# Packed two-pass attention scores, a moved projection, and matmul groups between the third branch's scores

## The chip, the core and the metric

The kernel runs on one core of a Trainium2 chip. The metric is the device time of one execution in microseconds (us); each version is run several times and the median is compared. A profiled execution, taken on its own, records every instruction of the engines: PE (TensorE, matmuls; its weight loads are listed as PEld), DVE (VectorE), ACT (ScalarE), POOL (GpSimd) and SP (which here issues the loads of weights).

## What is computed

A trunk of two layers on one sequence of 512 tokens by 1024 features. Each layer adds to its input the sum of three gated branches, and then a layer of retrieved experts. The three branches read column groups of one input projection: a recurrent branch (RG-LRU), forgetting attention (16 heads of 64) and an mLSTM (8 heads of 128). The change is in the second branch above all.

```python
def forgetting_attention(q, k, v, f_logit):
...
    qh = q.astype(f32).transpose(0, 2, 1, 3) * (d ** -0.5)
...
    c = jnp.cumsum(jax.nn.log_sigmoid(f_logit.astype(f32)), axis=1).transpose(0, 2, 1)
...
        s = jnp.einsum('bhqd,bhkd->bhqk', qb, kh) + cb[..., :, None] - c[:, :, None, :]
        s = jnp.where(kpos[None, :] <= qpos[:, None], s, -jnp.inf)
        return jnp.einsum('bhqk,bhkd->bhqd', jax.nn.softmax(s, axis=-1), vh)
...
def token_mixer(xn, w_in, ...):
    lru_in, fox_qkv, fox_f, ml_qkv, ml_if, ml_o, gate_in = split_columns(xn @ w_in)
    ya = rg_lru(causal_depthwise_conv(lru_in, conv_w, conv_b), wa, ba, wx, bx, lam)
    yb = forgetting_attention(...)
    yc = mlstm_mixer(...)
    merged = g[:, :, 0] * (ya @ w_br_lru) + g[:, :, 1] * (yb @ w_br_fox) + g[:, :, 2] * (yc @ w_br_mlstm)
    return merged @ w_out
...
        x = x + token_mixer(rms_norm(x, norm1_w[l]), ...)
        x = x + peer_ffn(rms_norm(x, norm2_w[l]), ...)
```

The term `cb` of the query's own row drops out of the softmax, so the kernel only needs `- c` of the key, by head.

## The kernel before

**Dense rounds.** All projections run as rounds. A round is four slots, a slot is 24 one-pass (fp32r) matmuls of 128x128 by 512 columns: the high part of the weights with the high and the low part of the activations, and the low part of the weights with the high one. SP streams each slot's 512 KB into a ring, a round ahead; POOL splits a slot's weights into high and low part (lines 873 and 876, one instruction each). Each engine follows its own list of work, written out by hand; semaphores join them. PSUM banks 0 to 3 take the four slots of a round, banks 4 to 7 the work beside them.

**Order of rounds in a layer** (`ROUNDS`): LRU, FZ (query and key of heads 0 to 3), FV (values), MA (merge of the recurrent branch), the transposes COLS, four attention rounds, MV, MB (merge of the attention), MO, four MQ rounds beside the mLSTM, MC, OUT, and then the queries and the experts. Slots 1 and 2 of a merge round project the gate; its third and fourth multiply the branch's output, in MA `y_hi_lru` and `y_lo` (written on lines 1529 and 2161), and the third waits for them.

**An attention round** i (heads 4i to 4i+3) has 16 units, four token blocks per head; unit u works on t = u % 4, with (t+1)*128 columns of scores. Its order on PE comes from `fox_steps`: S(u) score, T(u-2) transposes of the probabilities, V(u-3) values, Y output transposes, and C once a head. After each S, T and V stand two dense matmuls of the round FQ i (which projects the next heads) or, for i = 3, of MV. A score is one plain fp32 matmul (line 1180) with a query whose other head is zeroed by `q_scale`. C (line 1169) spreads the decay sums of a head over the partitions: two matmuls of `sel` and `row_parts` into bank 7, an ACT copy to `cb` (line 1654). DVE subtracts `cb` from the score into `sc` in SBUF (line 2253), adds the mask to the diagonal block (2257), takes the maximum (2259); ACT takes the exponential from SBUF (1679), copies the transposes (1658) and the outputs (1662). Queries and keys have two buffers, filled by ACT in `fox_query_key`. DVE also runs a block transpose of a weight tile (`turn_single`) in each quarter of a round, whose load and store SP issues, and the low part of the outputs at the round's end.

**An MQ round** i has two pairs of mLSTM heads. `scores_of(i, 0)` and `scores_of(i, 1)` put eight plain fp32 scores (line 1237) one after the other into banks 4 and 5, which DVE empties by weighing them with the decay (line 2321); the dense matmuls of the next round follow in groups of six. POOL makes the selection rows `sel` of the round (`gate_rows`, line 929) and splits weights.

## Time and profile before

| | us |
|---|---|
| median of three runs | 4436.26 |
| lowest and highest run | 4434.22, 4437.05 |
| the profiled execution | 4428.86 |
| its span (first to last instruction) | 4427.1 |
| PE busy in the span | 4278.4 |
| the stages from 58.0 to 244.5 us (LRU to COLS, layer 0) | 186.5 |
| the four attention rounds, layer 0 | 205.5 |

The profile gives, for each engine, the time in which it was busy; matmuls are pipelined, so a start says more than a duration. "x2" is a group of two matmuls of the same form. In brackets stands the idle time of the engine ahead of an instruction and what ended it. The clock is the one that the throttle granted to PE, as a share of full speed.

### The profile page before, as it was taken

How to read it: one execution, taken by the hardware profiler on the slowest of the kernel's cores; microseconds unless marked ns; L12 is line 12 of the kernel's file. 1: busy time of each engine (PE TensorE's matmuls, PEld its weight loads, DVE VectorE, ACT ScalarE, POOL GpSimd, SP SyncE). 2: the span in 40 equal slices, each digit the busy share in tenths (PEclk: the TensorE clock that was granted, in tenths of full speed). 3: DMA queues.
4: the chain of work that ended last, by engine and by line, in shares of the span. 5: the costliest groups of instructions: out<-in, count | busy, mean ns of one | idle time of the engine just before them, and what ended most of it. 6: DMA issues, size and time to landing. Idle time of an engine off the chain costs nothing.

```text
span 4427.1 us, 74587 instructions
## 1 busy us (share of the span) xinstructions
PE 4278.4 (97%) x21290; PEld 3665.3 (83%) x21290; DVE 3092.1 (70%) x5263; ACT 1800.0 (41%) x3318; POOL 2817.6 (64%) x1633
## 2 busy tenths in 40 slices
PE   8999999999999999999999999999999999999998
PEld 6777876779999998788777778767899999978887
DVE  6666435647788667898866664366487887678988
ACT  4145123124576663333331550231245766533333
POOL 6843764765577666676668438647655776756665
PEclk9999999999999999999999999999999999999999
DMA  3233844734599999999822339448246999989997
GB/s 108 91 105 105 261 149 137 230 99 138 198 352 348 314 302 308 346 354 348 294 82 90 110 96 290 133 133 245 78 143 208 350 359 305 316 300 346 351 349 273
DMA packets 494913, 1011.86 MB, mean 229 GB/s; under 512 B 51536, under 2 KB 320464, under 8 KB 491856
## 3 DMA queue, kind: packets, MB, share of 16 engines
q1 hardware_dynamic: 420656, 739.77, 51.7%
q0 software_dynamic: 73728, 268.47, 17.0%
q8 instruction: 74, 1.21, 0.1%
q14 instruction: 167, 1.37, 0.1%
q10 hardware_dynamic: 288, 1.05, 0.1%
HBM read 846.57 MB, written 162.53 MB: 228 GB/s over the span
## 4 chain that ended last, share of the span: by engine, by line
PE 84%; DMA 4%; DVE 3%; ACT 3%; issue 3%; POOL 2%; SPq 1%; DVEq 0%; ACTq 0%; POOLq 0%
PE bank L1367 13%; PE bank L1424 7%; PE bank L1419 7%; PE pair L1020 7%; PE bank L1429 7%; PE bank L1371 6%; PE bank L1020 6%; PE pair L1022 4%; PE bank L1398 3%; PE bank L1046 3%; PE bank L1022 3%; PE pair L1046 2%; PE bank L1087 2%; PE pair L1087 2%; DMA ring<-u_tab 2%
## 5 line engine op out<-in xcount | busy, mean ns | idle before, releaser
L873 POOL TENSOR_TENSOR w_hi<-ring,ones 128x1024 fp32r<-128x1024 f32 x272 | 540.6, 1988 | 702.4 <-PE bank L1046 238.8
L1367 PE MATMUL bank<-xT,w_hi 128*128 128x384 f32 x2048 | 710.1, 347 | 5.4 <-ACT w_hi L1846 3.4
L876 POOL TENSOR_TENSOR w_lo<-ring,w_hi 128x1024 fp32r<-128x1024 f32 x272 | 692.9, 2548 | 21.4
L1367 PE MATMUL bank<-xl_peer,w_hi 128*128 128x384 f32 x2048 | 689.5, 337 | 0.0
L860 POOL TENSOR_TENSOR w_lo<-ring,w_hi 128x1024 fp32r<-128x1024 f32 x192 | 462.9, 2412 | 306.8 <-ACT w_hi L1846 305.8
L867 POOL TENSOR_TENSOR cl<-att,ch 128x384 fp32r<-128x384 f32 x256 | 376.5, 1471 | 327.4 <-ACT ch L1921 315.5
L1852 ACT CAST w_hi<-ring 128x1024 fp32r<-128x1024 f32 x252 | 265.4, 1053 | 665.8 <-PE bank L1429 465.3
L2724 DVE TENSOR_TENSOR w_lo<-ring,w_hi 128x1024 fp32r<-128x1024 f32 x252 | 342.2, 1358 | 121.5 <-ACT w_hi L1852 119.7
L1419 PE MATMUL bank<-w_hi,ch 128*128 128x512 f32 x1524 | 389.4, 391 | 12.6 <-ACT ch L1921 12.6
L1371 PE MATMUL bank<-xT,w_lo 128*128 128x384 f32 x2048 | 396.9, 334 | 0.0
L1367 PEld LDWEIGHTS bank<-xT,w_hi 128*128 128x128 f32 x2048 | 388.7, 190 | 6.8 <-issue 3.8
L1424 PE MATMUL bank<-w_hi,cl 128*128 128x512 f32 x1524 | 390.7, 392 | 0.1
L1367 PEld LDWEIGHTS bank<-xl_peer,w_hi 128*128 128x128 f32 x2048 | 388.6, 190 | 0.0
L1429 PE MATMUL bank<-w_lo,ch 128*128 128x512 f32 x1524 | 387.1, 389 | 0.0
L1371 PEld LDWEIGHTS bank<-xT,w_lo 128*128 128x128 f32 x2048 | 358.6, 188 | 0.2
L1419 PEld LDWEIGHTS bank<-w_hi,ch 128*128 128x128 f32 x1524 | 285.4, 188 | 76.7 <-ACT w_hi L1852 16.3
L2660 DVE TENSOR_TENSOR qk<-bank,iota_k 128x512 f32<-128x512 f32 x384 | 246.7, 684 | 145.4 <-PE bank L1398 144.8
L1846 ACT CAST w_hi<-ring 128x1024 fp32r<-128x1024 f32 x192 | 201.7, 1051 | 355.9 <-PE bank L1371 225.5
L1424 PEld LDWEIGHTS bank<-w_hi,cl 128*128 128x128 f32 x1524 | 286.1, 189 | 65.8 <-POOL cl L867 6.9
L1429 PEld LDWEIGHTS bank<-w_lo,ch 128*128 128x128 f32 x1524 | 286.4, 188 | 59.8
L1878 ACT ACTIVATE qk<-qk,floor 128x128 f32<-128x128 f32 x768 | 244.4, 401 | 0.0
L1020 PE MATMUL bank<-xT,w_hi 128*128 128x512 f32 x576 | 226.2, 393 | 6.8 <-POOL w_lo L876 4.0
(404 smaller groups left out, 9416.1 us busy)
## 6 DMA issues: line engine op xcount, KB each, us to landing
ring<-v_tab SPq DMA_DIRECT2D x252, 512.0 KB, 7.0
ring<-w_stream SPq DMA_DIRECT2D x240, 512.0 KB, 3.8
g_spill<-gst SPq DMA_DIRECT2D x240, 192.0 KB, 4.6
vg<-w_spill SPq DMA_DIRECT2D x64, 704.0 KB, 10.2
att<-u_tab SPq DMA_DIRECT2D x320, 128.0 KB, 4.6
u_turned<-att SPq DMA_DIRECT2D x80, 512.0 KB, 5.6
ring<-u_tab SPq DMA_DIRECT2D x256, 128.0 KB, 3.6
ring<-u_turned SPq DMA_DIRECT2D x64, 512.0 KB, 5.6
```

The costliest lines, as they stand in the source:

```text
L860: nc.gpsimd.tensor_tensor(w_lo[s % 2][:, :], src[:, :], w_hi[s % 2][:, :].bitcast(F32), ALU.subtract)\
L867: nc.gpsimd.tensor_tensor(cl[s % 2][:, :], cf[s % 2], ch[s % 2][:, :].bitcast(F32), ALU.subtract)\
L873: nc.gpsimd.tensor_tensor(w_hi[b][:, 0:n], src, ones[:, 0:1].to_broadcast([P, n]), ALU.mult)\
L876: nc.gpsimd.tensor_tensor(w_lo[b][:, 0:n], src, w_hi[b][:, 0:n].bitcast(F32), ALU.subtract)\
L1020: nc.tensor.matmul(out, w(c)[part], x(c)[0], start=(c == 0 and part == 0), stop=False)
L1022: mm = nc.tensor.matmul(out, w(c)[0], x(c)[1], start=False, stop=(c == KC - 1))
L1367: nc.tensor.matmul(out, w_hi[s % 2][:, c * P:(c + 1) * P], dense_parts(c)[part], start=(c == 0 and part == 0), stop=False)
L1371: mm = nc.tensor.matmul(out, w_lo[s % 2][:, c * P:(c + 1) * P], dense_parts(c)[0], start=False, stop=(c == KC - 1))
L1419: nc.tensor.matmul(bank[acc[2 * t + h]][:, :], ch[s % 2][:, cols[t]], w_hi[s % 2][:, halves[h]], start=start, stop=False)
L1424: nc.tensor.matmul(bank[acc[2 * t + h]][:, :], cl[s % 2][:, cols[t]], w_hi[s % 2][:, halves[h]], start=False, stop=False)
L1429: mm = nc.tensor.matmul(bank[acc[2 * t + h]][:, :], ch[s % 2][:, cols[t]], w_lo[s % 2][:, halves[h]], start=False, stop=stop)
L2724: V.tensor_tensor(w_lo[s % 2][:, :], value_rows[min(i, 1)][s], w_hi[s % 2][:, :].bitcast(F32), ALU.subtract)\
```

## The change

- **Scores.** Query and key become packed tiles `fox_q`, `fox_k` of [128, 2, 512] fp32r, one pair of tiles for each of four heads, with a single buffer. They hold high and low parts of the head's 64 features; the other half of the second part holds a one-hot column of the head in the query (from `of_head`) and the negated decay sums in the key. A score is two one-pass matmuls over them, and the sums come with it. C, `cb`, `sc` and `prob_ready` go: DVE adds the mask in place in PSUM, takes the maximum from PSUM, and ACT's exponential reads PSUM and then frees the bank.
- **Order.** T stands before S, scores 0 and 1 of the next round stand at the end of a round (of the first, before FZ's last slot).
- **Parts.** ACT writes the high parts (`fox_query_high`, `fox_key_high`) and, once a layer, the sums (`fox_sums`); DVE writes the low parts (`fox_query_low`, `fox_key_low`) at units 3, 4, 10 to 13 and at the round's end, and takes `low_part` of y to unit 2 of the next round; POOL writes the head columns (`heads_of`) ahead of the splits that it then still has to do.
- **FZ** moves behind MA, also in SP's stream; `gate_products(1)` moves between two slots of FV. On ACT the values' copies move ahead of `decay_tanh(1)`, and one merge gate ahead of `lru_high(1)`.
- **Third branch.** The eight scores of an MQ round come in four blocks of two with a dense group of six after each; POOL splits slots 0 and 1 ahead of the selection rows of the round.

The core of the diff ("..." for what is left out):

```diff
-ROUNDS = dict(LRU=2, FZ=1, FV=2, MA=4, FQ=3, MV=2, MB=4, MO=2, MQ=4, MC=4, OUT=2, WQ=4, UE=NCHUNK // 4, VE=NCHUNK // 4)
+ROUNDS = dict(LRU=2, FV=2, MA=4, FZ=1, FQ=3, MV=2, MB=4, MO=2, MQ=4, MC=4, OUT=2, WQ=4, UE=NCHUNK // 4, VE=NCHUNK // 4)
...
-def fox_steps():
...
-    seq = [("C", 0)]
...
+def fox_steps(more):
...
+    seq = []
+    for k in range(2, 16 + 3):
+        if k < 18:
+            seq.append(("T", k - 2))
         if k < 16:
             seq.append(("S", k))
-        if k % 4 == 2 and k < 13:
-            seq.append(("C", k // 4 + 1))
-        if 2 <= k < 18:
-            seq.append(("T", k - 2))
+        if k > 16 and more:
+            seq.append(("S", k - 1))
         if k >= 3:
             seq.append(("V", k - 3))
             if (k - 3) % 8 == 7:
...
-        fox_q = [[[fox_proj[z][:, 2 * pp, :], fox_second[z][:, pp, :]] for pp in range(2)] for z in range(2)]
-        fox_k = [[fox_proj[z][:, 2 * pp + 1, :] for pp in range(2)] for z in range(2)]
...
+        fox_q = [[fox_tiles("fox_q00", qk_at), fox_tiles("fox_q01", qk_at + 8 * SEQ)],
+                 [fox_tiles("fox_q10", att_at + 4 * 3072), fox_tiles("fox_q11", att_at + 4 * 4608)]]
+        fox_k = [[fox_tiles("fox_k00", fox_more_at), fox_tiles("fox_k01", att_at)],
+                 [fox_tiles("fox_k10", att_at + 4 * 6656), fox_tiles("fox_k11", att_at + 4 * 5632)]]
+        half = lambda hp: slice(64 * hp, 64 * hp + 64)
...
+                def heads_of(i, pp, ph, j, s):
...
+                    for hp in range(2):
+                        other = half(1 - hp)
+                        nc.gpsimd.tensor_copy(fox_q[pp][hp][other, 1, :],
+                                                    dcol(of_head, 4 * i + (2 * pp + hp))[other, :].to_broadcast([64, SEQ]))\
+                            .then_inc(sel_ready.sem, 1)
...
                 split_rounds(L, "FV")
                 split_rounds(L, "MA")
+                split_round(L, "FZ", 0, (0,))
+                pool.wait_ge(lru_done.sem, lru_done.at(L, "LRU", 1, 1))
+                stand(pool)
+                heads_of(0, 0, "FZ", 0, 0)
+                split_round(L, "FZ", 0, (1, 2))
+                pool.wait_ge(proj_done, slots_done(L, "MA", 3, 4))
+                stand(pool)
+                heads_of(0, 1, "FZ", 0, 2)
+                split_round(L, "FZ", 0, (3,))
                 with pool.Fori(0, 3) as i:
-                    split_round(L, "FQ", i)
-                    pool.wait_ge(filled[7].sem, filled[7].at(L, "FQ", i, LAST_C + 1))
+                    split_round(L, "FQ", i, range(3))
+                    pool.wait_ge(filled[5].sem, filled[5].at(L, "FQ", i, 4))
                     stand(pool)
-                    forget_rows(i + 1)
+                    heads_of(i + 1, 0, "FQ", i, 2)
+                    split_round(L, "FQ", i, (3,))
+                    pool.wait_ge(filled[5].sem, filled[5].at(L, "FQ", i, 8))
+                    stand(pool)
+                    heads_of(i + 1, 1, "FQ", i, 3)
...
                 for i in range(1, 4):
+                    split_round(L, "MQ", i, (0, 1))
...
                     gate_rows(i)
-                    split_round(L, "MQ", i)
+                    split_round(L, "MQ", i, (2, 3))
...
-                for i in range(2):
-                    project_tokens(L, "FV", i, of_tile(xT), xl_of_tile)
+                project_tokens(L, "FV", 0, of_tile(xT), xl_of_tile, lambda: gate_products(1))
+                project_tokens(L, "FV", 1, of_tile(xT), xl_of_tile)
                 merge(L, "MA", y_hi_lru, ("LRU", 0, 2))
...
+                    t, h, b = u % 4, u // 4, 4 + u % 2
+                    pp, hp = h // 2, h % 2
+                    if u in (0, 8):
+                        for s in (2 * pp, 2 * pp + 1):
+                            pe.wait_ge(drained_sem[s], drnd(L, *fox_round(i)) + 2)
+                        pe.wait_ge(sel_ready.sem, sel_ready.at(L, "FQ", i, 2 * pp + 2))
+                    fill_wait(b, L, "FQ", i, u // 2)
+                    for a in range(2):
+                        mm = nc.tensor.matmul(bank[b][:, 0:(t + 1) * P], fox_q[pp][hp][:, a, t * P:(t + 1) * P],
+                                              fox_k[pp][hp][:, a, 0:(t + 1) * P], start=(a == 0), stop=(a == 1))
+                    mm.then_inc(filled[b].sem, 1)
...
+                for s in range(4):
+                    if s == 3:
+                        fox_scores(0, 0)
+                        fox_scores(0, 1)
+                    project(L, "FZ", 0, s, x_parts(xl_mix))
...
-                            fill_wait(7, L, "FQ", i, n7)
-                            for part in range(2):
-                                mm = nc.tensor.matmul(bank[7][:, :], sel[:, u, :], row_parts[:, part, :],
-                                                      start=(part == 0), stop=(part == 1))
-                            mm.then_inc(filled[7].sem, 1)
...
-                            nc.tensor.matmul(bank[b][:, 0:(t + 1) * P], fox_q[i % 2][pp][hp][:, t * P:(t + 1) * P],
-                                             fox_k[i % 2][pp][:, 0:(t + 1) * P], start=True, stop=True)\
...
+                        if kind == "S":
+                            fox_scores(i + u // 16, u % 16)
                         elif kind == "T":
-                            pe.wait_ge(prob_ready.sem, prob_ready.at(L, "FQ", i, u + 1))
+                            fill_wait(4 + u % 2, L, "FQ", i, u // 2 + 1)
                             fill_wait(6, L, "FQ", i, n6)
...
+                def scores_of(i, p, blocks):
...
+                    for s in blocks:
...
-                        share = [4, 2, 2, 2, 2, 2, 2]
+                        share = [1, 1, 1, 1, 2, 2, 2, 2, 2, 2]
...
                         beside = project_beside(L, "MC", 0, x_parts(xl_mix), 6, range(2))
-                        share = [4, 1, 1, 1, 1, 0, 0]
...
-                    scores_of(i, 0)
-                    scores_of(i, 1)
-                    dense()
+                    for p in range(2):
+                        for blocks in ((0, 1), (2, 3)):
+                            scores_of(i, p, blocks)
+                            dense()
...
+                def fox_query_high(i, s, hp):
...
+                    nc.scalar.activation(fox_q[s // 2][hp][half(hp), :, :],
+                                         bank[s][half(hp), :].unsqueeze(1).to_broadcast([64, 2, SEQ]),
+                                         ACT.Copy, scale=FOX_D ** -0.5).then_inc(fox_high[s].sem, 1)
...
+                def fox_key_high(i, s, hp):
...
+                    nc.scalar.copy(fox_k[s // 2][hp][half(hp), 0, :], bank[s][half(hp), :]).then_inc(fox_high[s].sem, 1)
...
+                def fox_sums(pp, hp):
...
+                    for part in range(2):
+                        at = 64 - 64 * hp + 32 * part
+                        nc.scalar.activation(fox_k[pp][hp][at:at + 32, 1, :], row_parts[0:32, part, :].bitcast(F32),
+                                             ACT.Copy, scale=-1.0)
...
-                for s in range(2):
-                    fox_query_key(0, s)
...
-                for s in range(2, 4):
-                    fox_query_key(0, s)
+                values(L, "FV", 0)
                 decay_tanh(1)
                 decay_exp(1)
                 decay_root(1)
-                values(L, "FV", 0)
+                values(L, "FV", 1)
+                gate(L, "MA", 0, 0, 0)
                 lru_high(L, 1)
-                values(L, "FV", 1)
-                for j in range(2):
-                    gate(L, "MA", 0, 0, j)
+                gate(L, "MA", 0, 0, 1)
...
+                act.wait_ge(rows_ready.sem, rows_ready.at(L, "G", 0, 3))
+                act.wait_ge(proj_done, slots_done(L, "MA", 3, 4))
+                stand(act)
+                for pp, hp in ((0, 0), (0, 1), (1, 1)):
+                    fox_sums(pp, hp)
...
+                for hp in range(2):
+                    fox_query_high(0, 0, hp)
+                for j in range(2):
+                    act.wait_ge(drained_sem[2 + j], drnd(L, "MA", 3) + 2)
+                stand(act)
+                fox_sums(1, 0)
+                for hp in range(2):
+                    fox_key_high(0, 1, hp)
+                for hp in range(2):
+                    fox_query_high(0, 2, hp)
...
+                def fox_exp(i, e):
...
+                    act.wait_ge(srow_ready.sem, srow_ready.at(L, "FQ", i, e + 1))
+                    nc.scalar.activation(pr[:, e % 2, 0:n], bank[4 + e % 2][:, 0:n], ACT.Exp,
+                                         bias=nmax[:, e:e + 1], accum_out=rsum[:, e:e + 1])\
+                        .then_inc(drained_sem[4 + e % 2], 1)
...
-                            act.wait_ge(filled[7].sem, filled[7].at(L, "FQ", i, n7 + 1))
-                            nc.scalar.copy(cb[:, u % 2, :], bank[7][:, :]).then_inc(drained_sem[7], 1)
...
                             nc.scalar.copy(pT[:, u % 2, 0:n], bank[6][:, 0:n]).then_inc(drained_sem[6], 1)
+                            if u in (0, 1):
+                                fox_key_high(i, 3, u)
+                            if i < 3 and u in (7, 8):
+                                fox_query_high(i + 1, 0, u - 7)
+                            if i < 3 and u in (9, 10):
+                                fox_key_high(i + 1, 1, u - 9)
+                            if i < 3 and u in (14, 15):
+                                fox_query_high(i + 1, 2, u - 14)
...
-                            nc.scalar.activation(pr[:, e % 2, 0:ne], sc[:, e % 2, 0:ne], ACT.Exp,
-                                                 bias=nmax[:, e:e + 1], accum_out=rsum[:, e:e + 1])\
...
-                        if i < 3 and dense and beside % 12 == 1 and beside > 1:
-                            fox_query_key(i + 1, beside // 12 - 1)
+                        if todo and (kind == "V" or (kind == "S" and u == 2)):
+                            fox_exp(*todo.pop(0))
...
+                def fox_query_low(i, s, hp):
...
+                    fox_high_wait(i, s, hp)
+                    q = fox_q[s // 2][hp]
+                    ins = V.scalar_tensor_tensor(out=q[half(1 - hp), 0, :], in0=bank[s][half(hp), :], scalar=FOX_D ** -0.5,
+                                                 in1=q[half(hp), 0, :].bitcast(F32), op0=ALU.mult, op1=ALU.subtract)
+                    if hp:
+                        ins.then_inc(drained_sem[s], 1)
...
+                def fox_key_low(i, s, hp):
...
+                    k = fox_k[s // 2][hp]
+                    V.tensor_copy(k[half(1 - hp), 0, :], bank[s][half(hp), :])
+                    ins = V.tensor_tensor(k[half(hp), 1, :], bank[s][half(hp), :], k[half(hp), 0, :].bitcast(F32), ALU.subtract)
+                    if hp:
+                        ins.then_inc(drained_sem[s], 1)
...
-                            V.tensor_tensor(sc[:, u % 2, 0:n], bank[b][:, 0:n], cb[:, h % 2, 0:n], ALU.subtract)\
-                                .then_inc(drained_sem[b], 1)
...
-                            diag = sc[:, u % 2, n - P:n]
+                            diag = bank[b][:, n - P:n]
                             c.step(V.tensor_tensor(diag, diag, mask_q[:, :], ALU.add))
                             c.wait()
-                            V.tensor_reduce(nmax[:, u:u + 1], sc[:, u % 2, 0:n], AX.X, ALU.max, negate=True)\
+                            V.tensor_reduce(nmax[:, u:u + 1], bank[b][:, 0:n], AX.X, ALU.max, negate=True)\
                                 .then_inc(srow_ready.sem, 1)
...
-                            dve.wait_ge(prob_ready.sem, prob_ready.at(L, "FQ", i, u))
+                            b = 4 + (u - 1) % 2
+                            dve.wait_ge(drained_sem[b], drained[b].at(L, "FQ", i, (u - 1) // 2 + 1))
                             V.reciprocal(rinv[:, u - 1:u], rsum[:, u - 1:u]).then_inc(rinv_ready.sem, 1)
+                        if u == 2 and not first:
+                            low_part(L, "FQ", i - 1, y_lo, yT, y_hi, 2)
+                        if u in (3, 4):
+                            fox_key_low(i, 3, u - 3)
+                        if u in (10, 11) and not last:
+                            fox_query_low(i + 1, 0, u - 10)
+                        if u in (12, 13) and not last:
+                            fox_key_low(i + 1, 1, u - 12)
                         if u % 4 == 3 and (u > 3 and not last or u == 3 and not first):
                             turn_single(L, "FQ", i if u > 3 else i - 1, u // 4 - 1 if u > 3 else 3)
-                    low_part(L, "FQ", i, y_lo, yT, y_hi, 2)
+                    if not last:
+                        for hp in range(2):
+                            fox_query_low(i + 1, 2, hp)
...
+                for hp in range(2):
+                    fox_query_low(0, 2, hp)
...
+                low_part(L, "FQ", 3, y_lo, yT, y_hi, 2)
...
```

## Rows read from the trace of the kernel before

**Rows 1.** The page's first part: busy us, share of the span, number of instructions.
```profile
PE 4278.4 (97%) x21290; PEld 3665.3 (83%) x21290; DVE 3092.1 (70%) x5263; ACT 1800.0 (41%) x3318; POOL 2817.6 (64%) x1633
```

**Rows 2.** The page's fourth part: the chain that ended last, by engine.
```profile
PE 84%; DMA 4%; DVE 3%; ACT 3%; issue 3%; POOL 2%; SPq 1%; DVEq 0%; ACTq 0%; POOLq 0%
```

**Rows 3.** Windows: length, busy PE, PEld, DVE, ACT, POOL, clock, DMA share, GB/s.
```profile
244.50:450.00 205.50, 195.78 (x1061) 152.62 (x1060) 132.85 (x272) 111.00 (x307) 73.07 (x36) 0.99 0.35 103
295.50:346.10 50.60, 48.59 (x264) 37.82 (x264) 34.42 (x69) 28.71 (x79) 18.53 (x10) 1.00 0.42 126
```

**Rows 4.** PE's timeline, a head of the second round: start, length, line, out<-in, count.
```profile
304.11 0.38 PE L1180 MATMUL bank<-qk,att 128*128 128x128 f32 x2
...
304.80 0.49 PE L1187 MATMUL bank<-ident,att 128*128 128x128 f32 x3
...
310.55 0.62 PE L1169 MATMUL bank<-row_parts,sel 128*128 128x512 f32 x2
311.02 0.27 PE L1187 MATMUL bank<-ident,att 128*128 128x128 f32 x1
...
311.36 0.39 PE L1046 MATMUL bank<-xT,w_lo 128*128 128x512 f32 x1
311.85 1.10 PE L1195 MATMUL bank<-vg,att 128*128 128x64 f32 x8
312.76 0.48 PE L1046 MATMUL bank<-xT,w_hi 128*128 128x512 f32 x1
...
313.31 1.02 PE L1180 MATMUL bank<-qk,att 128*128 128x512 f32 x2
...
314.63 0.38 PE L1187 MATMUL bank<-ident,att 128*128 128x128 f32 x2
...
316.00 0.39 PE L1180 MATMUL bank<-qk 128*128 128x128 f32 x2
```

**Rows 5.** PE's timeline at the seam of two rounds; idle before and its releaser.
```profile
300.78 0.33 PE L1187 MATMUL bank<-ident,att 128*128 128x128 f32 x1 [1.12 <-ACT att L1679]
```

**Rows 6.** Timeline of PE and of POOL at a seam of the mLSTM stage.
```profile
670.87 1.67 PE L1237 MATMUL bank<-qk 128*128 128x512 f32 x4
...
677.54 0.48 PE L1046 MATMUL bank<-xT,w_hi 128*128 128x512 f32 x1
...
671.90 1.89 POOL L873 TENSOR_TENSOR w_hi<-ring,ones 128x1024 fp32r<-128x1024 f32 x1
673.88 2.35 POOL L876 TENSOR_TENSOR w_lo<-ring,w_hi 128x1024 fp32r<-128x1024 f32 x1
```

**Rows 7.** PE's timeline, plain stretches: MA's third slot, and 384 columns among the experts.
```profile
167.78 0.39 PE L1020 MATMUL pair<-y_hi_lru,w_hi 128*128 128x512 f32 x1
...
168.69 0.39 PE L1020 MATMUL pair<-y_hi_lru,w_hi 128*128 128x512 f32 x1
...
1501.36 0.33 PE L1367 MATMUL bank<-xT,w_hi 128*128 128x384 f32 x1
...
1501.71 0.51 PE L1371 MATMUL bank<-xT,w_lo 128*128 128x384 f32 x2
```

**Rows 8.** Groups by line and form, DVE, second round: count, busy us, mean ns, idle before.
```profile
L2257 DVE TENSOR_TENSOR att<-att,mask_q 128x128 f32<-128x128 f32 x16 | 12.4, 772 | 0.5
...
L2259 DVE TENSOR_REDUCE floor<-att 128x1 f32<-128x512 f32 x4 | 2.7, 686 | 0.3 <-DVE att L2257 0.2
L2253 DVE TENSOR_TENSOR att<-bank,att 128x512 f32<-128x512 f32 x4 | 2.7, 682 | 1.7 <-PE bank L1180 1.7
...
L2253 DVE TENSOR_TENSOR att<-bank,att 128x128 f32<-128x128 f32 x4 | 1.1, 262 | 0.0
```

**Rows 9.** The same view, ACT.
```profile
L1679 ACT ACTIVATE att<-att,floor 128x512 f32<-128x512 f32 x4 | 2.9, 724 | 1.1 <-DVE floor L2259 0.8
```

**Rows 10.** Timeline of ACT and of DVE at the recurrent branch's end.
```profile
134.89 1.94 ACT L1529 CAST y_hi_lru<-big 128x2048 fp32r<-128x2048 f32 x1
...
136.86 3.72 DVE L2161 TENSOR_TENSOR y_lo<-big,y_hi_lru 128x2048 fp32r<-128x2048 f32 x1 [2.59 <-ACT y_hi_lru L1529]
```

144 lines of the change are left out of this document (56 added, 88 removed).

## The prediction

> **What bounds the kernel now.** I read the page's busy line first: PE is busy for 97% of the span [rows 1]. Then the chain of work that ended last: 84% of it is PE [rows 2]. So an edit pays only by what it takes from PE's order of work or from PE's waits; time on the other engines counts only where PE ends up waiting for it. Next the stretch of the four forgetting-attention rounds of layer 0 by window [rows 3]: 205.5 us, of which the second round has 50.6 (layer 1 runs the same loop). Last, PE's own lines in one head of the second round [rows 4], at the seam between two rounds [rows 5], and at a seam of the mLSTM stage [rows 6].
>
> In rows 4 the reader is to see starts, not durations, since matmuls overlap. A pair of dense one-pass (fp32r) matmuls of 512 columns costs 0.455 us, because four take 0.91 in a plain stretch [rows 7]. From score to transpose with one dense pair between them is 0.69 us at 128 columns and 1.32 at 512, so a plain fp32 score costs 0.235 and 0.865; 256 and 384 columns lie on the line between, 0.445 and 0.655. A head's four scores: 2.20 us. The spreading of the decay sums ("C") takes 0.47, and the values matmul behind it starts 0.49 after the last dense matmul instead of 0.23, since bank 7 has to be emptied first: 0.26. One head from score to score: 11.89.
>
> **Part 1, scores packed.** Each plain score becomes two one-pass matmuls over the same columns; C, its copy and its subtraction go. At 512 columns two cost 0.455, at 384 two cost 0.35 (1501.36 to 1501.71 in rows 7). Narrower one-pass matmuls are in no row. From below no 128-column stationary is shown faster than 0.114 (eight pieces in 0.91, the values row in rows 4), so 0.23 for a pair at either width; from above, twice the plain price, 0.89 at 256 and 0.47 at 128. I take 0.23 at 256, nearest to the 384 rows of the same kind, and 0.47 at 128, nearest to the plain row of the same width. Sum 1.505 instead of 2.20: 0.695 less. With C and its wait (0.73) a head comes to 11.89 - 1.425 = 10.465.
>
> The Trainium skill (TensorE: Matmul & The Clock Gate, LDWEIGHTS) prices a stationary load by its columns alone, 107 ns for 128; by that estimate the 128-column pair too would cost about 0.23 and the gain would be 7.7 us larger (0.24 on 32 heads). No run here shows such a matmul, and the sum below does without it.
>
> **Part 2, the seam.** Four heads at 11.89 and some 1.0 for two groups of output transposes (eight at 0.114 and a little) make 48.6 a round; the windows hold 205.5 - 194.2 = 11.3 more per layer, at the seams: C waits for the last output copy, and the first transpose waits 1.12 for the exponential [rows 5], which waits for a mask addition. In the new order two scores of the next round stand before the old round's end, so both waits go. What is late next? VectorE: its low parts of query and key (twelve instructions of 64x512 per round, at 0.68 as the like-sized row in rows 8, some 8 us) replace sixteen subtractions (682 ns at 512 columns, 262 at 128 [rows 8], the widths between on the line: 1.89 a head, 7.6 us). They stand in bunches, at units 2 to 4 with a low part of y and a block transpose that needs a DMA, and at 10 to 13. From a 512-wide score to its transpose PE has five dense pairs and three other groups, about 3.5 us; mask 0.3, maximum 0.69, exponential 0.72 plus its accumulator read [rows 8, 9], and four hand-overs of some 0.1 to 0.2 fill about 2.4. So about 1.1 us of slack, and 1 to 2 us of bunched work may outrun it once per round. I put 1.2 us of new waits on a round, between 0 and 3. A round: 4 x 10.465 + 1.0 + 1.2 = 44.0; four: 176 against 205.5, 29.5 per layer, **59 us** for both.
>
> The mask addition changes sides: it is now in place in PSUM. In rows 8 it averages 772 ns at 128 columns with both sources in SBUF, the subtraction from PSUM of the same width 262, which I take (0.3 above); a reduce that reads PSUM is not shown. The Trainium skill (VectorE: DVE Perf Modes, The TRN2 errata) speaks against the move: 120 fixed cycles from PSUM against 58 from SBUF, 0.065 us for each of 32 instructions, an estimated 2 us of VectorE per round. Rows 8 differ: 682 ns with a PSUM source, 686 without. Either way it is VectorE's time, inside the 0 to 3 above.
>
> Costs at nothing: POOL's head columns (four copies of 64x512 instead of one of 128x512) wait for score 7 or 15. Behind the second pair stands the split for the next round's first dense slot. From score 15 to that slot PE has nine dense pairs (4.1) and about 4.2 of other groups, 8.3; one split takes 4.3 (1.89 and the 2.35 behind it [rows 6]), two copies of 512 columns about 0.9 each by half the first figure, 6 in all. Cover 2 us; if it is gone, PE waits by the excess. ScalarE's high parts (four of 1024 and four of 512 elements per round, for six copies of 512 and four of C) add some 3 us to it and C's copies take 2.3 off: from 28.7 of 50.6 [rows 3] to about 30 of 44.
>
> **Part 3, the first projection moved.** FZ (96 one-pass matmuls, 21.8 us) moves from before FV to behind MA, with the same loads in the stream, and gate products now split FV. Its matmuls cost the same; what it covered is the recurrent branch's chain. Today y_lo is written by 136.86 + 3.72 = 140.6 and MA's third slot, which waits for it, starts at 167.78 [rows 7, 10]: 27.2 of lead. Moved, that slot could start at 146.0, and MA's first slot, at 5.45 a slot, would end at 140.5. But the high copy, at 134.89 today [rows 10], now stands behind a gate that needs that first slot; with 1.2 for the gate it begins at 141.7, and y_lo is written 1.97 + 3.72 later, at 147.4: a stall of 1.4 us. I put 1.5 per layer, between 0 and 4: **+3** (0 to 8). SP only reads its stream in the new order. FZ behind MA has the splits in time: the first slot is split while MA ends, and the head columns take 1.8 a pair.
>
> **Part 4, third-branch scores.** Between score start and first dense matmul lie 677.54 - 670.87 = 6.67 us [rows 6]; eight plain scores cost 2 x 2.20 = 4.40. The 2.27 left I put down to waits for the weighing of banks 4 and 5. In the change a dense group of six (1.36) follows each two scores, longer than one weighing of 512 columns (0.69 by the like-sized row of rows 8) and its hand-over, so the waits are covered; for three more changes between score and dense I allow 0.1 each, an estimate. 2.0 on eight seams: **16 us** (8 to 18). The dense group needs its split: POOL begins it at 671.90 today, behind the selection rows, so it would come at 676.2 [rows 6]; hence its move ahead. The wait for the floors in front of the seam depends on PE's later groups, which keep their places: no gain.
>
> **Sum.** -59 + 3 - 16 = -72. The profiled execution took 4428.86 (span 4427.1), so 4357 for it; it lies 7.4 under the median of the runs, 4436.26, against which I forecast **4364**.
>
> **Rivals.** (a) Narrow one-pass matmuls are no faster than plain ones up to 256 columns: 0.66 more on 32 heads, 21 us, 4385. For it: no row shows one. Against it: 384 columns run at one pass. (b) Waits replace waits: each round loses 3 more at its start, where VectorE's block transpose waits for its load behind the turn, and the next maximum behind that: 24 us, 4388. For it: the single buffer and shorter rounds; against it: 1.1 us of slack. (c) Slower: the score bank is now held until the exponential has read it, so the chain score, mask, maximum, exponential, transpose binds PE in most units. It decides from 0.56 us of excess per unit on average (72 over 128 units); if nine bunched units in 16 are late by 1.3 beyond the slack, that is 94 us, 4458. Against it: ScalarE would be at 30 of 44, VectorE, at 34.4 now [rows 3], no higher than that. (d) It does not do what it says: rounds stay at the pace of something else that I have not seen (POOL's splits late at each seam, dense groups uncovered): 4430.
>
> **How the numbers follow.** Forecast 0.56 (alone 4350 to 4379); (a) 0.16, (b) 0.18, (c) 0.05, (d) 0.05. Best end: scores at 1.265 and no new waits (41.9 a round), 76 us from attention, 18 from part 4, none lost: 4342. Worst end of (a) and (b) together with the LRU stall: about 4414. Leaving 0.1 on each side: 4343 to 4404. A difference under 0.2%, about 9 us, can't be told from none. Faster 0.90, same 0.04, slower 0.06.
>
> **What would show it.** Score pairs 0.455 and 0.35 apart at 512 and 384 columns, and the narrow ones by their starts; round windows near 44; no wait on C; PE's waits in a round named for the exponential or VectorE at units 3 to 5, not at the seam; a PE wait for y_lo of 0 to 4 us at MA's third slot; score stretches of the third branch with a dense group between pairs and no wait above 0.1 there. The prediction is wrong if rounds stay above 48 us, or if the dense groups of part 4 wait for a split.

## The result: 4396.9 us, about half of the gain that was forecast

The changed kernel takes 4396.9 us (median of five runs, 4394.29 to 4412.58) where the kernel before, in the runs that go with them, takes 4434.2. The ratio is 0.9928, with a 95% interval from 0.9913 to 0.9943; measured again beside the last experiments it is 0.9925 (0.9906 to 0.9943). It is faster by about 37 us between the medians, and by 32 us (25 to 39) going by the ratio, which is one of means; the time is in the range (4343 to 4404) but not in the forecast's own part of it (4350 to 4379): 72 us were forecast. Of the rivals (b), 4388, lies nearest.

The page of the changed kernel, first and fourth part, as in [rows 1, 2]:

```profile
PE 4238.2 (96%) x21226; PEld 3662.8 (83%) x21226; DVE 3053.8 (70%) x5231; ACT 1801.8 (41%) x3320; POOL 2831.5 (64%) x1659
...
PE 78%; DMA 6%; DVE 4%; issue 3%; ACT 3%; SPq 3%; POOL 1%; DVEq 0%; another core or an unknown queue 0%; ACTq 0%; POOLq 0%
```

PE is 40 us less busy, but its share of the chain has fallen from 84% to 78%, and DMA, VectorE and SyncE's queue have gained 2, 1 and 2 points. The work left PE as it should; part of the path now runs over a transfer.

**Where the time went, by stage.** Starts of the same lines on PE's timeline, both layers, from the two profiles (4427.1 and 4392.6 us of span, 34.5 less):

| stage | layer 0 | layer 1 | forecast, each layer |
|---|---|---|---|
| recurrent branch to COLS, without FZ | +1.8 | +1.9 | +1.5 |
| FZ and the four attention rounds | -21.0 | -20.0 | -29.5 |
| MQ scores to MC | -3.4 | -2.1 | -8 |
| all else | +8.0 | +0.3 | 0 |

The windows of layer 0 after the change: from COLS to MV's second round with FZ (the kernel before needs 206.5 us from COLS to there, 1 us more than the window in rows 3, and 21.8 for FZ: 228.3), then the four rounds alone, as in [rows 3].

```profile
225.38:432.69 207.31, 195.72 (x1126) 164.39 (x1125) 107.28 (x257) 116.49 (x316) 95.57 (x56) 0.98 0.37 113
248.16:293.26 45.10, 42.43 (x257) 35.93 (x256) 25.26 (x63) 26.25 (x74) 22.05 (x14) 1.00 0.39 114
293.26:340.00 46.74, 44.02 (x259) 37.11 (x258) 27.52 (x65) 27.61 (x77) 18.71 (x12) 0.96 0.43 131
340.00:385.44 45.44, 42.68 (x258) 35.86 (x257) 28.05 (x65) 27.51 (x77) 19.16 (x13) 1.00 0.46 137
385.44:432.69 47.25, 43.82 (x255) 36.63 (x253) 18.96 (x50) 23.68 (x71) 16.63 (x9) 0.96 0.25 78
```

45 to 47 us a round, not 44. Beside PE no engine is near full: VectorE is busy for at most 28 of 45 us, less than the 34.4 of before, ScalarE for at most 28, as before.

**A head itself is cheaper than forecast.** PE's timeline, one head of the second round without a wait, as in [rows 4]:

```profile
299.32 0.33 PE L1181 MATMUL bank<-fox_k,fox_q 128*128 128x128 f32 x2
299.49 0.45 PE L1061 MATMUL bank<-xT,w_hi 128*128 128x512 f32 x1
...
301.83 0.40 PE L1181 MATMUL bank<-fox_k,fox_q 128*128 128x256 f32 x2
302.07 0.63 PE L1061 MATMUL bank<-xl_mix,w_hi 128*128 128x512 f32 x2
...
304.24 0.52 PE L1181 MATMUL bank<-fox_k,fox_q 128*128 128x384 f32 x2
304.60 0.40 PE L1061 MATMUL bank<-xT,w_hi 128*128 128x512 f32 x1
...
307.10 0.62 PE L1181 MATMUL bank<-fox_k,fox_q 128*128 128x512 f32 x2
307.56 0.40 PE L1061 MATMUL bank<-xT,w_hi 128*128 128x512 f32 x1
...
309.50 0.33 PE L1181 MATMUL bank<-fox_k,fox_q 128*128 128x128 f32 x2
```

The pairs of score matmuls cost 0.17, 0.24, 0.36 and 0.46 us from their start to the next dense one: 1.23 in all, where 1.505 was taken. A head is 309.50 - 299.32 = 10.18 us instead of 10.465; four heads and two output groups (1.0) make 41.7. So the attention rounds of layer 0, 184.5 us, hold 184.5 - 166.9 = 17.6 us of waits and low clock.

**What PE waits for at the seam.** Four engines around the end of the second round: VectorE's block transpose (L2060), its reciprocal (L2321) and low parts of the next queries (L2288), ScalarE's exponential (L1688) and last output copy (L1717), PE's output transposes (L1221).

```profile
335.38 1.25 DVE L2060 STREAM_TRANSPOSE nwb<-vg 128x1024 f32<-128x1024 f32 x1 [3.69 <-DMA vg<-u_tab]
336.55 0.12 DVE L2321 RECIPROCAL floor<-floor 128x1 f32<-128x1 f32 x1
336.70 1.39 DVE L2288 SCALAR_TENSOR_TENSOR fox_q<-pair,fox_q 64x512 fp32r<-64x512 f32 x2
...
338.79 0.37 ACT L1688 ACTIVATE att<-bank,floor 128x128 f32<-128x128 f32 x1 [2.82 <-DVE floor L2316]
339.14 0.31 ACT L1717 ACTIVATE att<-bank,floor 128x64 f32<-128x64 f32 x1
339.50 0.66 PE L1221 MATMUL bank<-ident,att 128*128 128x128 f32 x4 [1.31 <-ACT att L1717]
```

Read backwards: PE waits 1.31 us for the copy, which stands behind the exponential of the next round's first score, which waits for VectorE, which did its low parts and that score's maximum late because the block transpose ahead of them had waited 3.69 us for its load. The pieces of the chain of waits over the same stretch (start, length, what) say the same from the other side:

```profile
326.75 0.48 PE pair L1061 x2
...
327.46 0.35 SPq L560
...
328.19 0.37 SPq L591
...
331.34 4.02 DMA vg<-u_tab
...
336.70 0.68 DVE fox_q L2288
```

PE's last matmul of a dense slot frees SyncE, which issues the ring load (L560), then the store of the block before (L591), and only then the next block's load. The waits of VectorE in the attention of layer 0, in all, times and longest, before and after:

```profile
DVE nwb L2014 <- DMA vg<-u_tab: 2.8, 3, 1.6
```

```profile
DVE nwb L2060 <- DMA vg<-u_tab: 26.6, 10, 4.6
```

Why later? The load's trigger is the end of a dense slot, the place of its use is a unit of VectorE. The first quarter of the second round, SyncE's queue and VectorE's transpose, before and after:

```profile
308.71 0.35 SPq L563 DMA_DIRECT2D ring<-w_stream  x1
310.10 2.54 SPq L587 DMA_DIRECT2D vg<-u_tab  x4
316.29 1.25 DVE L2014 STREAM_TRANSPOSE nwb<-vg 128x1024 f32<-128x1024 f32 x1
```

```profile
304.64 0.35 SPq L560 DMA_DIRECT2D ring<-w_stream  x1
306.03 2.64 SPq L584 DMA_DIRECT2D vg<-u_tab  x4
312.24 1.25 DVE L2060 STREAM_TRANSPOSE nwb<-vg 128x1024 f32<-128x1024 f32 x1 [3.38 <-DMA vg<-u_tab]
```

The load is no slower: the last of its four parts lands 7.4 us behind the issue of the ring load in both. But VectorE comes to the transpose 4.2 us behind that issue (312.24 - 3.38 - 304.64), where it came 7.5 behind it. Of the 3.3 us lost, 2.1 lie ahead of score 7: from the issue to its start pass 2.5 us (307.10 above) instead of 4.6 (313.31 in rows 4). A slot is twelve pairs of dense matmuls. Before, a round began with scores 0 and 1 and their pairs, and slot s ended one group behind score 4s+5; now those two scores stand in the round before, the slot ends two groups behind score 4s+5, C is gone from the way to score 4s+7, and the scores are shorter. The other 1.1 us lie behind its start: the score itself ends 0.4 us sooner, and VectorE has no subtraction (0.7) left between it and the transpose. Nor was there time to spare before: all but one of the twelve loads of layer 0 landed 7.2 to 8.4 us behind the ring load's issue, and inside a round VectorE came 6.8 to 8.0 us behind it.

**The clock.** The granted clock, averaged, is 0.989 instead of 0.993. Summed over windows of 2 us up to 4380, (1 - clock) x length is 29.0 us before and 44.3 after. It falls in pieces of 1.7 us each by this sum: 17 before, 26 after. Two stretches of the same waits ahead of the expert queries, columns as in [rows 3], before and after:

```profile
926.00:931.00 5.00, 2.83 (x12) 2.36 (x13) 4.02 (x7) 5.00 (x10) 0.00 (x0) 1.00 0.01 3
931.00:936.00 5.00, 5.00 (x23) 4.13 (x23) 0.00 (x0) 2.31 (x5) 1.89 (x1) 1.00 0.09 28
```

```profile
904.00:909.00 5.00, 2.21 (x15) 1.87 (x14) 4.48 (x7) 5.00 (x10) 0.00 (x0) 0.93 0.00 0
909.00:914.00 5.00, 5.00 (x18) 3.94 (x17) 0.88 (x2) 3.58 (x7) 0.00 (x0) 0.73 0.00 0
```

Both follow a wait of 2.79 us; after one the clock fell, after the other it did not. Over the whole traces, waits of PE of 2.0 us or more number 22 before, of which 15 were followed by a fall, and 28 after, of which 22 were; of the 18 and 15 waits from 1.2 to 2.0 us one each was. Of the nine more falls three are in the attention, two in the value rounds, one beside the mLSTM, and three (5.1 us) in stages that the change does not touch; they are most of the +8.3 of the table's last line.

### The profile page after: what moved, and what is told of

Its sections match the earlier page's. It is cut to its first block, busy times and chain, and to the rows that moved or that the text cites. A ratio compares the mean times of both kernels' runs of the same rounds, so it can differ in the third digit from the quotient of the medians.

```text
span 4392.6 us, 74162 instructions
## 1 busy us (share of the span) xinstructions
PE 4238.2 (96%) x21226; PEld 3662.8 (83%) x21226; DVE 3053.8 (70%) x5231; ACT 1801.8 (41%) x3320; POOL 2831.5 (64%) x1659
## 4 chain that ended last, share of the span: by engine, by line
PE 78%; DMA 6%; DVE 4%; issue 3%; ACT 3%; SPq 3%; POOL 1%; DVEq 0%; another core or an unknown queue 0%; ACTq 0%; POOLq 0%
PE bank L1388 13%; PE bank L1445 7%; PE bank L1440 7%; PE pair L1035 7%; PE bank L1450 7%; PE bank L1392 7%; PE bank L1035 6%; PE pair L1037 3%; PE bank L1419 3%; PE bank L1037 3%; PE bank L1104 2%; PE pair L1104 2%; PE bank L1061 2%; DMA ring<-v_tab 2%; DMA ring<-u_tab 2%
## 5 line engine op out<-in xcount | busy, mean ns | idle before, releaser
L1419 PE MATMUL bank<-qk 128*128 128x128 f32 x1536 | 206.2, 277 | 26.0 <-ACT qk L1924 24.0
```

What stands on the lines that cost most here:

```text
L1419: mm = nc.tensor.matmul(bank[b][:, j * P:(j + 1) * P], hot2[s % 2][:, j, :], hot1[s % 2][:, j, :], start=True, stop=True)
```

## Experiments

The ratios compare with the kernel before on the same chip. Differences between variants are between medians, partly from different chips, whose medians of the kernel before run from 4432.6 to 4438.2: some 4 us between two variants can't be told. "Stage A" is the window from COLS to MV's second round of layer 0 (207.3 us in the first profile of the changed kernel, 203.8 in a second one whose rounds have no fall of the clock), "stage M" the one from the first MQ score to MC (155.5 and 155.8; 158.9 before).

The stages hold falls of the clock, a different number in each profile. The table gives both, layer 0 and layer 1, less (1 - clock) x length (a fall can also cover a wait, so this is not exact):

| profile | stage A | stage M |
|---|---|---|
| kernel before, with 21.8 for FZ | 226.6, 226.9 | 157.2, 157.1 |
| changed kernel | 203.9, 203.4 | 153.8, 153.2 |
| changed kernel, again | 203.8, 205.0 | 154.1, 154.5 |
| 1: loads earlier in both stages | 197.6, 197.6 | 154.8, 154.2 |
| 1: loads earlier in the attention | 197.6, 197.6 | 153.2, 152.8 |
| 2: exponential behind the copy | 204.4, 204.1 | 158.0, 155.9 |
| 3: part 4 undone | 203.0, 203.5 | 157.6, 157.6 |
| 3: part 4 alone, with 21.8 for FZ | 226.8, 226.9 | 155.1, 152.7 |
| 4: transpose behind the variance term | 203.7, 203.7 | 153.3, 153.5 |
| 5: two small edits | 201.1, 203.4 | 155.3, 155.6 |
| 5: four edits | 195.1, 195.1 | 152.7, 152.9 |
| 5: and the low part of y later | 192.6, 192.6 | 152.9, 153.3 |
| 6: filler matmuls | 203.9, 203.2 | 155.9, 153.2 |

Outside these stages the totals vary too: from the expert queries of layer 0 to the recurrent products of layer 1, which no edit touches, the profiles take 1319 to 1330 us, counted in the same way.

**1. Loads earlier.** SyncE does the store and the load ahead of its wait for the slot:

```diff
                 for s in range(4):
+                    if first:
+                        beside(s)
                     sp.wait_ge(proj_done, 4 * (L * NROUND + r) + (s + 1 if s > 1 else s + crossed + 1))
                     sp.dma_start(ring[s][:, :], src(s)).then_inc(w_ready[s], 16)
-                    if beside:
+                    if beside and not first:
                         beside(s)
```

> The changed kernel; in the rounds with single block transposes (attention and third-branch scores) SyncE issues the store of the last block and the load of the next ahead of its wait for the dense slot instead of behind the ring load that follows this wait. All work stays. Theory A (the load for the block transpose comes late, VectorE waits up to 4.6 us for it and all that is queued behind it is late): the transposes' waits, 26.6 us in the attention of layer 0, fall under 5 us, the rounds of attention go from 45.2-46.7 to about 42.5-43, the third-branch stage loses its waits behind the transposes (about 4 us a layer), some drops of the clock at 1.7 us go with them: 25 to 40 us less than 4396.9, about 4364. Theory B (the order of VectorE's low parts and ScalarE's exponential ahead of the last output copy makes the wait at the seam): the transposes no longer wait, but PE still waits 1 to 2 us at each seam: at most 8 us less, about 4390.

Measured 4387.6 us (ratio 0.9890, 0.9871 to 0.9908), 23 short of theory A's figure and near theory B's. But the stages disagree with theory B: stage A falls to 199.3 us in both layers, its rounds are 43.4 us apart where theory A has 42.5 to 43, no transpose of the attention waits, and PE's waits at the seams of the rounds are gone but for 0.86 us at each. Stage M of layer 0 grows to 159.9, but 3.4 of the 4.5 us are two more falls of the clock, and in layer 1 it does not grow; by the table about 1 us a layer is lost there, not the 4 that were to be won. Two block transposes stand some 8 us apart there, the store of the first, which waits for it, is ahead of the next load, and SyncE's ring load now queues behind both. Theory A holds for the attention; its sum was wrong for the mLSTM.

> The kernel before, with the same early issue of stores and loads for the single block transposes as in the run above. Theory A says that before the change the loads came just in time (waits of 2.8 us in the attention of layer 0, none of them passed on to PE), so nothing is gained: within 5 us of 4434. If the loads had been the limit before the change as well, it would gain as much as the changed kernel does, 25 us or more.

Measured 4436.2 (ratio 1.0002, 0.999 to 1.0014): nothing, as theory A says. Before the change the loads came just in time.

> The changed kernel with the early issue of stores and loads in the attention rounds alone; the third-branch stage as changed. Theory A: the attention keeps the 8 us a layer that the earlier loads gave there (from the first transposes of the gate columns to the second value round 199.3 us instead of 207.3), and the third-branch stage, which the earlier loads made 4.5 us longer a layer, is back at 155.5: 4396.9 less 16, about 4381, that is 6 us less than with early loads in both stages. If the loss in the third-branch stage was not due to the order of its loads, no more than 4387.

Measured 4385.2 (0.9885, 0.9868 to 0.9902), 12 us under the changed kernel where 16 were expected; stage M is back at 154.9. That it would be 6 us under the run with both stages early can't be seen: the medians lie 2.4 apart. The windows of stages A and M:

```profile
224.12:423.41 199.29, 193.44 (x1126) 163.39 (x1125) 111.02 (x257) 116.18 (x316) 95.54 (x56) 0.99 0.36 117
600.52:755.41 154.89, 145.21 (x570) 103.39 (x568) 88.84 (x93) 58.73 (x108) 63.84 (x35) 0.99 0.43 129
```

And the transposes of the attention, all twelve of layer 0, by line (busy, mean, idle before):

```profile
L2062 DVE STREAM_TRANSPOSE nwb<-vg 128x1024 f32<-128x1024 f32 x12 | 14.8, 1231 | 0.1
```

26.6 us of waits have become 0.1, and stage A is shorter by 4.5 to 8 us in layer 0 according to which profile of the changed kernel it is set against; by the table, without the falls, by about 6 in each layer (5.8 to 7.4).

**2. The order on ScalarE**, theory B by itself: the exponential moves behind the last output copy, loads unchanged.

```diff
-                        if todo and (kind == "V" or (kind == "S" and u == 2)):
+                        if todo and (kind == "V" and u != 14 or (kind == "S" and u == 2)):
                             fox_exp(*todo.pop(0))
+                            if kind == "V" and u == 15:
+                                fox_exp(*todo.pop(0))
```

> The changed kernel with ScalarE's exponential of the next round's first score behind the last output copy of the round instead of ahead of it; loads as changed. Theory B (order on ScalarE makes the wait at the seam): the gap at each of six seams, 0.9 to 2.3 us, goes: 8 us or more faster, about 4388. Theory A (the late load holds VectorE, and with it the reciprocal, the low parts and that exponential): the wait moves from the output transposes to the next round's first transposes, at most 0.5 us a seam is won: within 4 us of 4397.

Measured 4396.5 (0.9912, 0.9899 to 0.9926), stage A 206.1. PE's wait at the first seam has moved from the output transposes to the next round's first transposes:

```profile
291.84 0.33 PE L1205 MATMUL bank<-ident,att 128*128 128x128 f32 x1 [1.19 <-ACT att L1688]
```

Theory B falls: the order only says who shows the wait.

**3. Part 4 by itself.** Undone in the changed kernel and done alone in the kernel before, by the edits of the diff:

```diff
-                    for p in range(2):
-                        for blocks in ((0, 1), (2, 3)):
-                            scores_of(i, p, blocks)
-                            dense()
+                    for p in range(2):
+                        scores_of(i, p, range(4))
+                    dense()
...
-                        share = [1, 1, 1, 1, 2, 2, 2, 2, 2, 2]
+                        share = [4, 2, 2, 2, 2, 2, 2]
```

> The changed kernel with the third branch's scores as before (eight scores in a row, then four dense groups; POOL's splits behind the selection rows): part 4 undone, the rest stays. The prediction's step (2.0 us on each of eight seams) says 16 us slower, about 4413. The traces (third-branch stage 3.4 and 2.1 us shorter after the change, with new waits of 10.6 us behind VectorE) say about 5 us slower, about 4402.

> The kernel before with part 4 alone (scores in blocks of two with a dense group behind each, POOL's splits 0 and 1 ahead of the selection rows). By the prediction's step 16 us faster, about 4418; by the traces 5 us faster, about 4429, with waits for VectorE's variance term behind a block transpose that waits for its load in place of the waits for the weighing.

Undone: 4401.6 (0.9918, 0.9901 to 0.9935), stage M 157.6. Alone: 4431.9 (0.9984, 0.9972 to 0.9995), stage M 155.1. Alone it is 6 us faster than its kernel before. Undone, the time can't tell it from the changed kernel: both lie about 37 us under their kernel before. By the table the stage is 157 to 158 us without part 4 and 153 to 155 in most profiles with it, up to 158.0 in one whose edit lies elsewhere: 2 to 4.4 us a layer in most, at most some 10 in all, not 16. The trace of the changed kernel shows what took the rest, VectorE and PE in the second MQ round:

```profile
682.72 1.25 DVE L2060 STREAM_TRANSPOSE nwb<-fox_more 128x1024 f32<-128x1024 f32 x1 [2.34 <-DMA fox_more<-u_tab]
683.88 0.65 DVE L2410 TENSOR_TENSOR att<-bank,att 128x512 f32<-128x512 f32 x1
684.59 1.13 PE L1278 MATMUL bank<-att,inv 128*128 128x512 f32 x2 [1.83 <-DVE att L2410]
```

**4. That transpose behind the variance term.**

```diff
-                    turn_single(L, "MQ", i, 0)
                     variance(i, 0)
+                    turn_single(L, "MQ", i, 0)
```

> The changed kernel; in the third-branch rounds VectorE does the first block transpose of a round behind the first variance term instead of ahead of it. Theory A: PE's waits for this term (1.83 and 2.10 us in layer 0, 1.72 and 1.42 in layer 1) came from the transpose in front of it that waits 2.3 to 2.6 us for its load; they go, 7 us and perhaps two drops of the clock: about 4388. Rival: VectorE as a whole is the bound of that stretch with the dense groups moved forward; then the wait only moves to the next of PE's waits for it and the time stays within 3 us of 4397.

Measured 4398.5 (0.9916, 0.99 to 0.9933): no gain. The wait for the variance term is gone, and stage M is 153.3, 2.2 shorter, of which 1.7 are a fall of the clock. But a wait ahead of the seam that had shrunk to 0.37 and 0.79 behind those waits is now 2.27 at both seams (1.56 and 2.31 in the kernel before):

```profile
692.62 0.74 PE L1245 MATMUL bank<-row_parts,sel 128*128 128x512 f32 x2 [2.27 <-ACT floor L1774]
```

So the late load costs little there by itself. Of the four dense groups that stood behind the eighth score one is left there; the other three now fill the score stretch and are missing in front of the chain over VectorE and ScalarE that follows. The last MQ round won 0.5 us (28.8 us from its first score to MC, 29.3 before).

**5. The other two waits, and all edits together.** ScalarE's high copy goes ahead of the merge gate; in the last attention round VectorE's low parts of the last keys go ahead of the transpose and of the low part of y:

```diff
-                gate(L, "MA", 0, 0, 0)
                 lru_high(L, 1)
+                gate(L, "MA", 0, 0, 0)
...
-                        if u == 2 and not first:
+                        if u == (5 if last else 2) and not first:
                             low_part(L, "FQ", i - 1, y_lo, yT, y_hi, 2)
-                        if u in (3, 4):
+                        if last and u == 3:
+                            for hp in range(2):
+                                fox_key_low(i, 3, hp)
+                        if not last and u in (3, 4):
                             fox_key_low(i, 3, u - 3)
```

> The changed kernel, unaltered, measured beside the two runs below and the kernel before, so that all are compared on one chip. By the first measurement 0.9928 of the kernel before, about 4400; with the wait pattern of its first profile: 16 to 17 us a layer more in the attention than clean heads at 10.18 us would give.

4397.5 (0.9925, 0.9906 to 0.9943), as at first.

> The changed kernel with the two smaller edits alone: in the last attention round VectorE's low parts of the last keys ahead of the block transpose and of the low part of y, and ScalarE's high copy of the recurrent branch ahead of the merge gate. Loads and third branch as changed. If the edits are worth what the trace shows (a wait of 2.46 us and one of 1.52 us a layer, and at most a drop of the clock each layer), 8 us less than the changed kernel, 5 to 11. If the late block transpose takes their place, under 4 us.

4395.0 (0.9908, 0.9889 to 0.9927): 2.5 us less where 8 were expected, and under what a run can tell. In its trace both waits are gone, but stage A is still 202.8 and 203.4: the late transposes still set the rounds.

> The changed kernel with four edits: early stores and loads in the attention rounds (16 us by the traces), the third-branch transpose behind the variance term (7), VectorE's low parts of the last keys ahead of the block transpose and of the low part of y in the last attention round (2.1 to 2.5 us a layer and the clock's drop behind it, 5 to 8 in all), and ScalarE's high copy of the recurrent branch ahead of the merge gate (1.5 us a layer, 3). Sum about 31 to 34 us, some of it moved to later waits: about 4366, range 4358 to 4380.

4369.4 (0.9859, 0.9841 to 0.9876): 28 us less than the changed kernel, near the sum. Not all of it is the edits': by the table stages A and M are 18 to 22 us shorter, both layers together, the wait for y_lo another 3, and the profile has 16 falls of the clock where the changed kernel's have 22 and 26.

```profile
223.46:418.52 195.06, 191.57 (x1125) 161.99 (x1124) 109.20 (x257) 115.93 (x316) 95.49 (x56) 1.00 0.37 120
```

With the loads in time the small edits count: stage A is 4.2 us shorter than with the loads alone, in both layers; 1.7 of it is a fall of the clock.

> The version with all four edits, and VectorE's low part of y at unit 5 instead of unit 2 in every attention round. The remaining wait of PE at unit 3 of each round (0.84 us, for a probability copy that waits for the exponential behind this low part and the mask) goes: 3 rounds a layer, 5 us less than with four edits, about 4364; if only the wait's place changes, 4369.

4367.2 (0.985, 0.9831 to 0.9869), stage A 192.6, which is 2.5 us less again; in the total that can't be told from the run before it. It is the fastest version here, 30 us under the changed kernel and 67 under the one before.

**6. The clock.** Filler matmuls in one long wait of PE, once a layer:

```diff
+                    pe.wait_ge(drained_sem[2], drnd(L, "MC", 1) + 1)
+                    for n in range(18):
+                        nc.tensor.matmul(bank[2][:, :], xT[:, n % KC, 0:P], xT[:, n % KC, :], start=True, stop=True)
                     for s in range(2, 4):
                         project(L, "MC", 1, s, y_parts(y_hi))
```

> The changed kernel with 18 idle matmuls of 512 columns (18 x 0.2275 = 4.1 us, results thrown away) where PE waits 4.2 us for POOL's split in the third-branch merge, once a layer. Nothing else is touched, and no work of the others moves. If a fall of the granted clock is what follows an idle TensorE, the falls behind this wait (1.7 us in layer 0 and 3.4 in layer 1 of the changed kernel's profile) go: in the profile full clock there, and 3 to 5 us less than 4397 in the median if no other fall takes their place. If the clock fell for the engine's load as such, the falls stay or come earlier and the time does not drop.

4392.9 (0.9911, 0.9893 to 0.9928). Windows around the wait in layer 1, without the filler and with it:

```profile
2977.00:2982.00 5.00, 1.09 (x3) 0.90 (x4) 4.34 (x3) 0.56 (x1) 4.92 (x3) 0.82 1.00 260
2982.00:2987.00 5.00, 5.00 (x13) 3.89 (x12) 2.87 (x2) 0.49 (x1) 4.41 (x2) 0.50 1.13 228
```

```profile
2971.00:2976.00 5.00, 5.00 (x23) 4.13 (x23) 4.03 (x4) 0.00 (x0) 4.08 (x2) 1.00 0.66 186
2976.00:2981.00 5.00, 4.83 (x21) 3.68 (x20) 3.88 (x3) 1.05 (x1) 4.92 (x3) 1.00 1.11 230
```

A clock of 0.50, the lower of its two levels, for a whole window after the wait; with the filler no fall behind this wait, in either layer. The medians differ by 4 to 5 us, as the profile's 5.1 us of falls would have it, but that is within what their intervals leave open, and on this chip the kernel before was 1.5 us faster too. The profile with the filler has 23 falls in all, those without 26 and 22.

## Where the prediction was right, and the step that failed

- **What bounds the kernel: right.** PE's order and PE's waits; all that was won or lost showed there.
- **Part 1, scores: right in kind, too small.** C, its copy and its wait are gone, 1.71 us a head instead of 1.425. What was mis-sized is the 128-column pair: 0.17 us where 0.47 was taken, from the plain row of the same width. At 256 columns it was 0.24, and 0.23 was taken. Rival (a) is out. The estimate by the Trainium skill's load price (0.23 for the 128-column pair; twice 107 ns would be 0.21) came nearer, and it too was high. The same page of the Trainium skill (TensorE: Matmul & The Clock Gate, Back-to-back issue gap) gives 81 ns per matmul for a stream of loads and matmuls at 128 columns, and the trace is close to that: 0.17 for two.
- **Part 2, the seam: this step failed.** The prediction said that both seam waits go and put 1.2 us of new waits on a round, from VectorE's own work and a slack of 1.1 us. It named the block transpose "that needs a DMA" but put no time on its load. The load is tied to the end of a dense slot, and the new order and the shorter units bring VectorE to the transpose 4.2 to 5.8 us behind the ring load's issue inside a round, where the load needs 7.2 us and more (6.2 once). 26.6 us of VectorE's time in layer 0's attention waited for it, and a round took 3.4 to 5.5 us more than its clean 41.7, low clock included. Run a_loads_fq puts it right by changing the time of the load alone: 199.3 us, against 228.3 - 29.5 = 198.8 that the sum said. That it then meets the sum is in part luck: the heads are 4.6 us a layer cheaper than the sum had them, and the waits and the low clock that are left take that up. Rival (b), with this very mechanism, had 0.18 and 24 us; it should have been the forecast, had the four loads' issue and landing been set against the distance from slot end to unit, which SyncE's queue in the trace before would have shown.
- VectorE's total was no danger: the mask addition in PSUM is 0.29 us, from SBUF it was 0.77 [rows 8], and the maximum of 512 columns takes 692 ns from PSUM and took 686 from SBUF. The Trainium skill's higher fixed cost from PSUM (VectorE: DVE Perf Modes, The TRN2 errata; 0.065 us by the prediction's estimate) does not show in either:

```profile
L2314 DVE TENSOR_TENSOR bank<-bank,mask_q 128x128 f32<-128x128 f32 x64 | 18.8, 293 | 49.7 <-PE bank L1181 49.2
L2316 DVE TENSOR_REDUCE floor<-bank 128x1 f32<-128x512 f32 x16 | 11.1, 692 | 0.5
```

- **"Costs at nothing": POOL right, one wait missed.** No split for a dense slot of the attention came late. But in the last round the dense matmuls are of MV, which needs bank 3 early, and that bank is now emptied by VectorE behind the low part of y and a block transpose: PE waits 2.46 us in layer 0 and 2.63 in layer 1. The prediction did not look at who else uses the banks whose emptying it moved.

```profile
395.68 0.50 PE L1080 MATMUL pair<-w_hi,xT 128*128 128x512 f32 x1 [2.46 <-DVE fox_k L2298]
```

- **Part 3: right in its step.** PE's wait at MA's third slot, for y_lo, is 1.52 us in both layers, as the sum gave:

```profile
148.56 0.47 PE L1035 MATMUL pair<-y_hi_lru,w_hi 128*128 128x512 f32 x1 [1.52 <-DVE y_lo L2207]
```

  The stage's +1.8 and +1.9 us also hold a fall of the clock each (1.7), and a wait of 1.41 us for a split in the second value round is gone; neither was foreseen. The two go together: the profile of a_loads_fq has no fall there, and the wait of 1.41 is back.
- **Part 4: mis-sized.** The score stretches lost their waits, as said, but the four seams of layer 0 won 1.5, 1.2, 0.2 and 0.5 us instead of 2.0 each (a fall of the clock in the third), those of layer 1 2.1 in all. The dense groups were taken from behind the eighth score, where they covered something: new waits for the variance term come there (1.83 and 2.10 us in layer 0). "PE's later groups, which keep their places" overlooked that these groups now come sooner behind the scores than the chain that they wait for.
- **Left out altogether: the clock.** Nine more falls of 1.7 us, 15 us, of which 5.1 in stages that the change leaves alone.

The account of the 37.5 us between the forecast's 72 and the profile's 34.5: the attention has 18 (59 less 41; three falls, 5.1, are in it, and 13 of waits beyond the forecast's, 22 if the 9 that the cheaper heads gave back are left out. By the table, both layers together, 12 to 14 us went with the loads in time, 5 with the order of the last round's low parts and 5 with the low part of y at unit 5), part 4 has 10.5 (16 less 5.5; one fall in it), part 3 has 0.7, all else 8.3 (three falls, 0.9 at the program's start, and 2.3 that were not followed).

**What stays open.** Why the same wait is followed by a fall of the clock in one execution and not in the other was not tried; so whether the three more falls outside the change's stages belong to it is not settled. The profiles of the kernel before and of its two variants hold 14 to 17 falls, those of the changed kernel and its variants with late loads 22 to 26, those with early loads 16 to 26: earlier loads alone don't bring the clock back. Why stage M differs by up to 5 us, low clock left out, between profiles that have the same work in it was not followed.

## What to carry to other kernels

When an order is changed, list for each transfer what triggers its issue and which step uses it, and count the steps between the two in both orders: a load can become late without being touched. An engine that is idle for a third of the time still holds the path if one instruction in its queue waits for a transfer. Dense work that is put into one gap is taken out of another; price the place that it leaves.

## Not expected of the hardware

- Behind two one-pass matmuls with different stationaries and 128 columns the next matmul started 0.17 us later, so 0.085 each; plain fp32 took 0.235 for the same score.
- Adding a 128x128 mask took 0.29 us in place in PSUM and 0.75 us on average with both sources in SBUF, on the same engine.
- Falls of the granted clock came in pieces of 1.7 us lost. In the two profiles 37 of 50 waits of PE of 2.0 us or more were followed by one, and 2 of 33 from 1.2 to 2.0 us; 18 filler matmuls in one such wait of 4.2 us kept the clock up in both layers.
